# Decode attention with its eight rows written out, key copies alternating between VectorE and ScalarE, and the prompt's norm moved into rows 1 to 4

## The chip, the cores and the metric

The kernel runs on one core of a Trainium2 chip. The metric is the device time of one launch in microseconds (us), the median of three runs. One further execution was taken by the hardware profiler; all rows below are of that one, with times from the start of its span. TensorE appears in the rows as PE (its weight loads as PEld), VectorE as DVE, ScalarE as ACT, GpSimd as POOL and SyncE as SP.

## What is computed

One inference step of a decoder with two layers, on 512 prompt tokens and 64 sample tokens (eight sequences, "rows" below, with eight new tokens each). Each layer has two feed-forward parts and between them three parallel branches; one of the branches is a differential attention. For the sample tokens it attends to 1024 cached keys per sequence, in eight pages of 128, and to the new tokens:

```
s = einsum('bqhd,bkhd->bhqk', q, k) * DH_C ** -0.5 - slopes * dist      # 8 maps = 4 heads x 2
p = softmax(s);  attn = p[:, :, 0] - lam * p[:, :, 1]
o = einsum('bhqk,bkhe->bqhe', attn, v)
o = rms_norm(o, subln_w, 1e-5) * (1 - lam_init)                          # over the 128 values of a head
```

The last line is applied to prompt tokens and sample tokens alike.

## The kernel before

The program is a loop over the two layers, and in it a series of stages with a barrier between them: first feed-forward, projections, prompt attention, sample attention, a second projection, the recurrence, the merge of the branches, second feed-forward. Only `sample_attention` (line 1034) is touched by the diff. It finds the prompt's attention results, not yet normed, in `y[:, 8:12, 0:512]` (one plane of 128 partitions for each of four heads) and writes the 64 sample columns behind them; then it norms all 576 columns of each head.

The stage is one block in which each engine has its own list of instructions; named steps on semaphores order them (`Q` for TensorE, `A` for ScalarE, `V` for VectorE, `G` for GpSimd; with a `t` for the counters inside the loop). The eight rows are worked in a hardware loop of two turns with four rows each (`NU = 4`).

For one row b the work is this. SP loads eight key pages and eight value pages, with two sets of buffers for each; the page numbers are read into SP's registers before (`page_numbers`), and rows 0 and 1 have their keys from the stage before. TensorE turns the keys (`turn_keys`, line 1127): eight groups of four transposes, group n into PSUM tile `E[n % 2]`, so that a group waits for the copy of the group two before it. The copies into `kt` are made by ScalarE for groups 0 to 4 and 6 (line 1201) and by VectorE for groups 5 and 7 (line 1264). GpSimd lays the row's queries out in `qs`. TensorE makes the scores (line 1137, new tokens 1140) into `D[0]` and `D[1]`; VectorE scales them and adds the position terms (line 1268), finds the maximum and negates it; ScalarE takes Exp (line 1215); VectorE makes reciprocals and combines the two maps' weights in `e1`; TensorE turns the weights (line 1156) into `E[0]`; ScalarE copies them to `at` (line 1221); TensorE multiplies with the values (line 1170, "pv"); ScalarE copies the result (`rows`), TensorE turns it back (line 1146), ScalarE puts it into `y` (line 1208).

TensorE's order within a turn of the loop looks one row ahead:

```
turn_keys(0); scores(0)
for u in range(NU):
    if u + 1 < NU: turn_keys(u + 1)
    (wait weights u)  turn u
    if u: back(u - 1)
    if u + 1 < NU: scores(u + 1)
    (wait turned u)   pv u
back(NU - 1)
```

At the turn of the loop, between rows 3 and 4, there is no look-ahead. ScalarE copies row u + 1's keys behind the Exp of row u, but for u = 0 copies four of them ahead of it. VectorE first waits for three small tables that ScalarE's queue loads at the start (position terms and `comb`), and computes `e0` from them (line 1255), before any of its other work.

Behind the loop comes the norm: for each of the four heads a square of 576 columns (line 1237, ScalarE), a sum over partitions by matmuls with ones (line 1178), Ln and Exp (lines 1245, 1248) for the reciprocal root, a product with the plane (line 1292) and a scaling (line 1294) on VectorE, with two buffers each.

Of the kernel before, what the change touches and what calls it, by code (L numbers as in the profile page):

```python
# [170 lines left out]
class Core:  # L171
# [862 lines left out]
    def sample_attention(self, l, proj, y, vtok, tile):  # L1034
        nc, io = self.nc, self.io
        A, V, Q, G = self.stage_steps("sample")
        At, Vt, Qt, Gt = self.stage_steps("sample", True)
        KB, n_at, NU = 4 * NT, HC * TS, 4
        kt_at = tile.at[0]
# [15 lines left out]
        places = []  # L1055
        places += self.early_pages()
        for a, b in ((self.r0 + 4 * KB, self.r0 + 8 * KB), (self.ring, self.r0), (tile.at[0], LIMIT)):
            places += range(a, b - 4 * DB + 1, 4 * DB)
# [3 lines left out]
        who = lambda n: (At, Vt)[n in (5, 7)]  # L1062

        with nc.Block() as block:
            @block.sync
            def _(sp):
                ck = io["cache_k"].rearrange("l g t m d -> t (l g) (m d)")
                cv = io["cache_v"].rearrange("l g t m d -> t (l g) (m d)")
                pool_n = io["cache_k"].shape[1]
                def page_loads(page, src, pages, loaded):  # L1070
                    for j in range(NPG):
                        sp.dma_start(pages[j][:], src[:, ds(l * pool_n + page[j], 1), :].rearrange("t a n -> t (a n)"))\
                          .then_inc(loaded, 16)
# [12 lines left out]
            def _(pool):  # L1086
                self.credits(pool, (At, Vt, Qt, Gt))
                G.own(pool)
                G.did(pool.memset(qs[:], 0.0), "zero")
                for s in range(2):  # L1090
                    pool.memset(self.junk[:, 13 + s:14 + s], 0.0).then_inc(kload[s], 16 * NPG)
                G.own(pool)

                with pool.Fori(0, NB // NU) as t:
                    Gt.loop(t)
                    for u in range(NU):
                        if u:
                            Qt.wait(pool, f"scores{u - 1}", t)
                        else:
                            Qt.wait(pool, f"scores{NU - 1}", t - 1)  # L1100
                        for hf in range(2):
                            r = slice(64 * hf, 64 * hf + 64)
                            Gt.own(pool)
                            Gt.did(pool.tensor_copy(qs[r, :, hf * TS:hf * TS + TS],
                                                    proj[r, 12:16, ds(t * (NU * TS) + (u * TS + TP), TS)]),
                                   f"q{u}" if hf else None)
                Gt.end(NB // NU)

            @block.tensor
            def _(pe):  # L1110
                with pe.Fori(0, NB // NU) as t:
                    Qt.loop(t)

                    def turn_keys(u):
                        s = u % 2
                        for n in range(2 * CB):
                            hf, c = divmod(n, CB)
                            if n == 0:
                                pe.wait_ge(kload[s], t * (16 * NPG * NU // 2) + 16 * NPG * (u // 2 + 1))
                            if n >= 2:  # L1120
                                who(n - 2).wait(pe, f"kt{u}_{n - 2}", t)
                            elif u:
                                who(n + 6).wait(pe, f"kt{u - 1}_{n + 6}", t)
                            else:
                                who(n + 6).wait(pe, f"kt{NU - 1}_{n + 6}", t - 1)
                            for j in range(4):
                                tr = pe.transpose(self.E[n % 2][:, 0, j * P:(j + 1) * P],
                                                  kp[s][hf * 4 + j][:, c * P:(c + 1) * P], self.ident[:])
                            Qt.did(tr, f"kturn{u}_{n}")

                    def scores(u):
                        Gt.wait(pe, f"q{u}", t)
                        At.wait(pe, f"kt{u}_6", t)
                        Vt.wait(pe, f"kt{u}_7", t)
                        for hf in range(2):
                            for c in range(CB):
                                pe.matmul(self.D[0][strip(c), hf, :], qs[:, c, :], kt[:, c, hf * 512:(hf + 1) * 512],
                                          start=True, stop=True)
                        for c in range(CB):
                            mm = pe.matmul(self.D[1][strip(c), 0, 0:NS], qs[:, c, :], proj[:, 16 + c, TP:NT],  # L1140
                                           start=True, stop=True)
                        Qt.did(mm, f"scores{u}")

                    def back(u):
                        At.wait(pe, f"rows{u}", t)
# [1011 lines left out]
```

## Time and profile before

| what | us |
|---|---|
| median of three runs | 4049.2 (4043.1 to 4051.12) |
| the profiled execution's own time | 4044.38 |
| its span, first to last instruction | 4042.6 |
| PE busy in the span | 3667.5 (91%) |
| DVE busy | 1566.5 (39%) |
| ACT busy | 1156.3 (29%) |
| POOL busy | 369.9 (9%) |
| first Exp of the sample stage, layer one and two, from the span's start | 826.21 and 2813.02 |

The busy shares are means over all stages. A timeline row has the start, the time it spans, engine, source line, operation, what it writes and reads, the count of instructions merged into it, and in brackets the idle time ahead of it with what ended it; an engine name with q (SPq) is its queue of DMA issues. A row of the grouped view has line, engine, operation, shapes and count, then total busy time and mean nanoseconds of one, then idle time ahead. The granted clock is a share of TensorE's 2.4 GHz: 1.00 is that level, 0.50 is 1.2 GHz.

### The profile page before, as it was taken

How to read it: one execution, taken by the hardware profiler on the slowest of the kernel's cores; microseconds unless marked ns; L12 is line 12 of the kernel's file. 1: busy time of each engine (PE TensorE's matmuls, PEld its weight loads, DVE VectorE, ACT ScalarE, POOL GpSimd, SP SyncE). 2: the span in 40 equal slices, each digit the busy share in tenths (PEclk: the TensorE clock that was granted, in tenths of full speed). 3: DMA queues.
4: the chain of work that ended last, by engine and by line, in shares of the span. 5: the costliest groups of instructions: out<-in, count | busy, mean ns of one | idle time of the engine just before them, and what ended most of it. 6: DMA issues, size and time to landing. Idle time of an engine off the chain costs nothing. (4 is left out here: it accounts for less than half of the span.)

```text
span 4042.6 us, 81476 instructions
## 1 busy us (share of the span) xinstructions
PE 3667.5 (91%) x32956; PEld 3439.9 (85%) x32956; DVE 1566.5 (39%) x2280; ACT 1156.3 (29%) x1829; POOL 369.9 (9%) x602
## 2 busy tenths in 40 slices
PE   6999899888899988999989998997888998989997
PEld 5999898756877788999989997986687777989997
DVE  4332423523544454333343334244244444543333
ACT  2222222333332342222232222133323233322222
POOL 0000003300233200000000000033002331000000
PEclk9999999978999999999989999998889899999998
DMA  2232323372211152222222323234621111422322
GB/s 78 74 87 80 94 74 105 100 260 88 63 33 33 30 167 68 83 83 83 63 79 76 88 76 90 83 107 138 229 73 46 33 44 59 153 65 73 88 77 66
DMA packets 524937, 352.84 MB, mean 87 GB/s; under 512 B 33314, under 2 KB 474572, under 8 KB 523954
## 3 DMA queue, kind: packets, MB, share of 16 engines
q1 hardware_dynamic: 503214, 342.64, 27.8%
q10 hardware_dynamic: 21508, 7.28, 0.7%
q8 instruction: 142, 2.33, 0.2%
q14 instruction: 73, 0.60, 0.0%
HBM read 321.34 MB, written 28.51 MB: 87 GB/s over the span
## 5 line engine op out<-in xcount | busy, mean ns | idle before, releaser
L299 PE MATMUL dense<-h_hi,whi 128*128 128x288 f32 x4032 | 1205.0, 299 | 64.9 <-DVE h_lo L445 58.0
L300 PE MATMUL dense<-h_lo,whi 128*128 128x288 f32 x4032 | 1196.5, 297 | 0.0
L301 PE MATMUL dense<-h_hi,wlo 128*128 128x288 f32 x4032 | 1191.9, 296 | 0.0
L283 DVE TENSOR_TENSOR wlo<-raw,whi 128x1024 fp32r<-128x1024 f32 (+1 forms) x444 | 518.0, 1167 | 1388.1 <-ACT whi L279 1387.9
L279 ACT ACTIVATE whi<-raw 128x1024 fp32r<-128x1024 f32 (+1 forms) x444 | 450.1, 1015 | 1528.8 <-PE dense L301 1457.1
L299 PEld LDWEIGHTS dense<-h_hi,whi 128*128 128x128 f32 x4032 | 761.6, 189 | 72.7 <-issue 60.4
L301 PEld LDWEIGHTS dense<-h_hi,wlo 128*128 128x128 f32 x4032 | 766.3, 190 | 0.0
L300 PEld LDWEIGHTS dense<-h_lo,whi 128*128 128x128 f32 x4032 | 763.9, 189 | 0.0
L299 PE MATMUL dense<-ffn_a_hi,whi 128*128 128x288 f32 x1408 | 416.8, 296 | 0.0
L300 PE MATMUL dense<-ffn_a_lo,whi 128*128 128x288 f32 x1408 | 415.4, 295 | 0.0
L301 PE MATMUL dense<-ffn_a_hi,wlo 128*128 128x288 f32 x1408 | 413.9, 294 | 0.0
L331 PE MATMUL dense<-h_hi,whi 128*128 128x288 f32 x768 | 262.0, 341 | 10.2 <-DVE wlo L317 10.2
L301 PEld LDWEIGHTS dense<-ffn_a_hi,wlo 128*128 128x128 f32 x1408 | 265.2, 188 | 0.0
L300 PEld LDWEIGHTS dense<-ffn_a_lo,whi 128*128 128x128 f32 x1408 | 264.2, 188 | 0.0
L299 PEld LDWEIGHTS dense<-ffn_a_hi,whi 128*128 128x128 f32 x1408 | 263.7, 187 | 0.0
L332 PE MATMUL dense<-h_lo,whi 128*128 128x288 f32 x768 | 230.3, 300 | 0.0
L333 PE MATMUL dense<-h_hi,wlo 128*128 128x288 f32 x768 | 229.8, 299 | 0.0
L269 POOL MEMSET junk<- 128x1 f32 x104 | 4.3, 99 | 2412.6 <-POOLq L262 2412.6
L331 PEld LDWEIGHTS dense<-h_hi,whi 128*128 128x128 f32 x768 | 147.7, 192 | 32.9 <-issue 18.2
L332 PEld LDWEIGHTS dense<-h_lo,whi 128*128 128x128 f32 x768 | 148.7, 194 | 3.9 <-issue 1.4
L333 PEld LDWEIGHTS dense<-h_hi,wlo 128*128 128x128 f32 x768 | 148.3, 193 | 0.0
L299 PE MATMUL dense<-y_hi,whi 128*128 128x288 f32 x384 | 118.7, 309 | 31.5 <-DVE y_lo L1985 21.8
(343 smaller groups left out, 4796.9 us busy)
## 6 DMA issues: line engine op xcount, KB each, us to landing
raw<-in_w_in_dram SPq DMA_DIRECT2D x124, 512.0 KB, 3.9
raw<-in_ffn_w_gate_dram SPq DMA_DIRECT2D x88, 512.0 KB, 3.8
raw<-in_ffn_w_up_dram SPq DMA_DIRECT2D x88, 512.0 KB, 3.8
page<-in_cache_v_dram SPq DMA_DIRECT2D x128, 256.0 KB, 5.5
raw<-in_ffn_w_down_dram SPq DMA_DIRECT2D x64, 384.0 KB, 3.3
page<-in_cache_k_dram SPq DMA_DIRECT2D x96, 256.0 KB, 4.0
raw<-in_ffn_w_down_dram SPq DMA_DIRECT2D x64, 320.0 KB, 3.2
merge_gate<-gates_scratch SPq DMA_DIRECT2D x16, 864.0 KB, 5.2
```

Of the source, the lines that this page charges most:

```text
L269: pool.memset(self.junk[:, i:i + 1], 0.0).then_inc(s, n)
L279: act.activation(self.whi[s][:, 0:n, :], self.raw[s][:, 0:n, :], ACT.Copy).then_inc(self.w_hi, 1)
L283: dve.tensor_tensor(self.wlo[s][:, 0:n, :], self.raw[s][:, 0:n, :], self.whi[s][:, 0:n, :].bitcast(F32), ALU.subtract)\
L299: pe.matmul(o, w_hi, hi[:, c, t], start=(first and c == 0), stop=False)
L300: pe.matmul(o, w_hi, lo[:, c, t], start=False, stop=False)
L301: mm = pe.matmul(o, w_lo, hi[:, c, t], start=False, stop=(last and c == chunks - 1))
L331: pe.matmul(o, w_hi, self.h_hi[:, c, t], start=(c == 0), stop=False)
L332: pe.matmul(o, w_hi, self.h_lo[:, c, t], start=False, stop=False)
L333: mm = pe.matmul(o, w_lo, self.h_hi[:, c, t], start=False, stop=(c == KD - 1))
```

## The change

The hardware loop goes: the eight rows are written out one after another on every engine, with plain step counters, and the look-ahead runs from row to row through all eight. Key group n is copied by VectorE when n is even (from `E[0]`) and by ScalarE when n is odd (from `E[1]`), four each. VectorE copies groups 0 and 2 of the next row behind its negated maximum, ahead of its wait for Exp, and groups 4 and 6 behind the weights; ScalarE copies its four behind Exp. At the start of the stage VectorE's copies of row 0 stand behind its wait for the tables and the computing of `e0`.

The norm of the 512 prompt columns is done inside rows 1 to 4, head b - 1 in row b (`head_at`): its square on ScalarE at the end of row b - 1, its sum on TensorE between the turned keys and the turning of the weights, Ln behind ScalarE's key copies, Exp behind the output copy, product and scaling on VectorE behind the row's last key copies. The scores of the next row wait for that Ln, since the sum uses a part of `D[1]` into which the scores of the new tokens go. What is left behind the rows is one norm of the 64 sample columns of all four heads together, 256 columns. The norm's buffers move to the region of `x`, which is spilled at that time. GpSimd gives fewer starting credits. The list of places for the pages loses its last entry, which the first 32 places never reached.

```diff
-        At, Vt, Qt, Gt = self.stage_steps("sample", True)
-        KB, n_at, NU = 4 * NT, HC * TS, 4
-        kt_at = tile.at[0]
+        KB, n_at = 4 * NT, HC * TS
...
-        norm = self.region("subnorm", kt_at)
-        sq, rstd = ([norm(f"{n}{i}", [P, NT]) for i in range(2)] for n in ("sq", "rstd"))
+        norm = self.region("subnorm", self.x_at)
+        sq, rstd = norm("sq", [P, TP]), norm("rstd", [P, TP])
+        sq_s, rstd_s = norm("sq_s", [P, HC, NS]), norm("rstd_s", [P, HC, NS])
+        head_at = lambda b: b - 1 if 1 <= b <= HC else None
...
-        who = lambda n: (At, Vt)[n in (5, 7)]
+        who = lambda n: (V, A)[n % 2]
...
             def _(sp):
-                        Qt.wait(sp, f"pv{(b - 2) % NU}", (b - 2) // NU)
+                        Q.wait(sp, f"pv{b - 2}")
...
-                        Qt.wait(sp, f"kturn{b % NU}_7", b // NU)
+                        Q.wait(sp, f"kturn{b}_7")
...
             def _(pool):
-                self.credits(pool, (At, Vt, Qt, Gt))
+                for s in range(2):
+                    pool.memset(self.junk[:, s:s + 1], 0.0).then_inc(kload[s], 16 * NPG)
...
             def _(pe):
-                with pe.Fori(0, NB // NU) as t:
...
+                def scores(b):
+                    G.wait(pe, f"q{b}")
+                    V.wait(pe, f"kt{b}_6")
+                    A.wait(pe, f"kt{b}_7")
+                    if b and head_at(b - 1) is not None:
+                        A.wait(pe, f"log{head_at(b - 1)}")
...
+                turn_keys(0)
+                scores(0)
+                for b in range(NB):
+                    if b + 1 < NB:
+                        turn_keys(b + 1)
+                    V.wait(pe, f"weights{b}")
+                    h = head_at(b)
+                    if h is not None:
+                        A.wait(pe, f"sq{h}")
+                        Q.did(pe.matmul(self.D[1][:, 0, :], self.ones[:], sq[:], start=True, stop=True), f"sum{h}")
...
+                    Q.did(mm, f"turn{b}")
+                    if b:
+                        back(b - 1)
+                    if b + 1 < NB:
+                        scores(b + 1)
...
+                    Q.did(mm, f"pv{b}")
+                back(NB - 1)
+                A.wait(pe, "sq_s")
+                Q.did(pe.matmul(self.D[1][:, 0, 0:HC * NS], self.ones[:], sq_s[:].rearrange("p h t -> p (h t)"),
+                                start=True, stop=True), "sum_s")
...
             def _(act):
+                def keys(b):
+                    for n in range(1, 2 * CB, 2):
...
+                keys(0)
+                for b in range(NB):
+                    V.wait(act, f"negmax{b}")
+                    A.own(act)
+                    A.did(act.activation(S[:], S[:], ACT.Exp, bias=mx[:, 1:2], scale=1.0, accum_out=ex[:, 0:1]), f"exp{b}")
+                    if b + 1 < NB:
+                        keys(b + 1)
+                    h = head_at(b)
+                    if h is not None:
+                        Q.wait(act, f"sum{h}")
+                        if h:
+                            V.wait(act, f"scaled_y{h - 1}")
+                        A.own(act)
+                        A.did(act.activation(rstd[:], self.D[1][:, 0, :], ACT.Ln, bias=self.eps[:, 1:2], scale=1.0 / P), f"log{h}")
+                    Q.wait(act, f"turn{b}")
...
+                    if b:
+                        out(b - 1)
+                    if h is not None:
+                        A.did(act.activation(rstd[:], rstd[:], ACT.Exp, scale=-0.5), f"rstd{h}")
+                    if head_at(b + 1) is not None:
+                        h = head_at(b + 1)
+                        A.did(act.activation(sq[:], y[:, 8 + h, 0:TP], ACT.Square), f"sq{h}")
+                    Q.wait(act, f"pv{b}")
...
+                out(NB - 1)
+                A.own(act)
+                A.did(act.activation(sq_s[:], y[:, 8:12, TP:NT], ACT.Square), "sq_s")
+                Q.wait(act, "sum_s")
...
             def _(dve):
+                keys(0, (0, 2, 4, 6))
+                for b in range(NB):
+                    Q.wait(dve, f"scores{b}")
...
+                    V.did(dve.tensor_scalar(mx[:, 1:2], mx[:, 0:1], -1.0, None, ALU.mult), f"negmax{b}")
+                    if b + 1 < NB:
+                        keys(b + 1, (0, 2))
+                    A.wait(dve, f"exp{b}")
...
+                    if b + 1 < NB:
+                        keys(b + 1, (4, 6))
+                    h = head_at(b)
+                    if h is not None:
+                        yh = y[:, 8 + h, 0:TP]
+                        A.wait(dve, f"rstd{h}")
+                        V.did(dve.tensor_tensor(rstd[:], rstd[:], yh, ALU.mult))
+                        V.own(dve)
+                        V.did(dve.tensor_scalar(yh, rstd[:], self.vec[:, sw:sw + 1], self.one_li[:], ALU.mult, ALU.mult),
+                              f"scaled_y{h}")
```

## Rows read from the trace of the kernel before

**Rows 1.** Timeline of ScalarE, the Exp of rows 0, 3, 4, 7; layer two 0, 7.

```profile
826.21 1.20 ACT L1215 ACTIVATE sample_S<-sample_S,sample_mx 128x1088 f32<-128x1088 f32 x1
...
870.98 1.20 ACT L1215 ACTIVATE sample_S<-sample_S,sample_mx 128x1088 f32<-128x1088 f32 x1 [0.53 <-DVE sample_mx L1277]
...
894.38 1.20 ACT L1215 ACTIVATE sample_S<-sample_S,sample_mx 128x1088 f32<-128x1088 f32 x1
...
939.22 1.20 ACT L1215 ACTIVATE sample_S<-sample_S,sample_mx 128x1088 f32<-128x1088 f32 x1 [0.53 <-DVE sample_mx L1277]
...
2813.02 1.20 ACT L1215 ACTIVATE sample_S<-sample_S,sample_mx 128x1088 f32<-128x1088 f32 x1
...
2924.68 1.20 ACT L1215 ACTIVATE sample_S<-sample_S,sample_mx 128x1088 f32<-128x1088 f32 x1 [0.52 <-DVE sample_mx L1277]
```

**Rows 2.** Timeline of all engines, one row at full clock in the second layer.

```profile
2828.65 1.20 ACT L1215 ACTIVATE sample_S<-sample_S,sample_mx 128x1088 f32<-128x1088 f32 x1
...
2830.62 4.24 PE L1127 MATMUL extra<-ident,page 128*128 128x128 f32 x24 [1.41 <-ACT sample_kt L1201]
...
2834.70 2.10 PE L1156 MATMUL extra<-sample_e,sample_S 128*128 128x32 f32 x18
...
2836.99 1.92 PE L1137 MATMUL dense<-sample_kt,sample_qs 128*32 128x512 f32 x16
...
2837.43 0.20 ACT L1208 ACTIVATE y<-dense 128x32 f32 x1
...
2839.09 1.23 DVE L1268 SCALAR_TENSOR_TENSOR sample_S<-dense,sample_past 128x1024 f32<-128x1024 f32 x1 [3.41 <-PE dense L1140]
...
2842.07 1.20 ACT L1215 ACTIVATE sample_S<-sample_S,sample_mx 128x1088 f32<-128x1088 f32 x1 [0.53 <-DVE sample_mx L1277]
```

**Rows 3.** Timeline of the norm behind the loop, first layer, its ends and first sums.

```profile
949.80 1.25 ACT L1237 ACTIVATE subnorm_sq<-y 128x576 f32<-128x576 f32 x2
...
950.54 4.21 PE L1178 MATMUL dense<-subnorm_sq,ones 128*128 128x288 f32 x8 [1.17 <-ACT subnorm_sq L1237]
...
960.55 0.58 DVE L1294 TENSOR_SCALAR y<-subnorm_rstd,vec,one_li 128x576 f32<-128x576 f32 x1
```

**Rows 4.** Timeline of SP's DMA queue: the key loads of rows 4 and 5.

```profile
856.88 3.99 SPq L1072 DMA_DIRECT2D page<-in_cache_k_dram  x8
...
870.61 4.02 SPq L1072 DMA_DIRECT2D page<-in_cache_k_dram  x8
```

**Rows 5.** The page's DMA issues: KB each, median us to landing.

```profile
page<-in_cache_k_dram SPq DMA_DIRECT2D x8, 256.0 KB
```

**Rows 6.** Groups of instructions in the first layer's stage, shapes kept apart.

```profile
L1201 ACT ACTIVATE sample_kt<-extra 128x512 f32<-128x512 f32 x48 | 28.7, 597 | 24.0 <-PE extra L1127 23.4
...
L1264 DVE COPY sample_kt<-extra 128x512 f32<-128x512 f32 x16 | 11.1, 692 | 42.9 <-PE extra L1127 42.9
...
L1292 DVE TENSOR_TENSOR subnorm_rstd<-subnorm_rstd,y 128x576 f32<-128x576 f32 x4 | 3.0, 758 | 14.6 <-ACT subnorm_rstd L1248 14.6
...
L1294 DVE TENSOR_SCALAR y<-subnorm_rstd,vec,one_li 128x576 f32<-128x576 f32 x4 | 2.3, 579 | 0.1
```

**Rows 7.** Stretches: length, busy PE, PEld, DVE, ACT, POOL; granted clock, DMA share, GB/s.

```profile
811.20:819.50 8.30, 7.48 (x32) 6.00 (x32) 0.94 (x2) 4.79 (x7) 0.41 (x2) 0.50 0.28 100
...
819.70:823.00 3.30, 2.43 (x28) 1.00 (x28) 0.88 (x2) 0.00 (x0) 0.00 (x0) 0.98 0.31 84
...
841.00:842.50 1.50, 0.00 (x0) 0.00 (x0) 0.27 (x2) 1.47 (x3) 0.00 (x0) 1.00 1.05 396
...
844.00:847.00 3.00, 3.00 (x13) 2.22 (x12) 0.69 (x1) 1.33 (x3) 0.00 (x0) 0.50 0.77 238
```

**Rows 8.** Timeline of the first layer's stage start, TensorE and VectorE.

```profile
813.99 5.85 PE L1127 MATMUL extra<-ident,page 128*128 128x128 f32 x24 [0.75 <-ACT sample_kt L1201]
...
815.28 0.25 DVE L1255 SCALAR_TENSOR_TENSOR sample_e<-sample_comb,nlam 128x32 f32<-128x32 f32 x1 [15.23 <-DMA sample_comb<-in_combine_dram]
...
820.71 1.92 PE L1137 MATMUL dense<-sample_kt,sample_qs 128*32 128x512 f32 x16 [0.87 <-DVE sample_kt L1264]
```

More of the change, by code:

```diff
@@ L1086, in _ @@
             def _(pool):
-                self.credits(pool, (At, Vt, Qt, Gt))
+                for s in range(2):
+                    pool.memset(self.junk[:, s:s + 1], 0.0).then_inc(kload[s], 16 * NPG)
                 G.own(pool)
                 G.did(pool.memset(qs[:], 0.0), "zero")
[L1090 to L1106, printed above, removed]
@@ L1107, in _ @@
-                Gt.end(NB // NU)
+                for b in range(NB):
+                    if b:
+                        Q.wait(pool, f"scores{b - 1}")
+                    for hf in range(2):
+                        r = slice(64 * hf, 64 * hf + 64)
+                        G.own(pool)
+                        G.did(pool.tensor_copy(qs[r, :, hf * TS:hf * TS + TS],
+                                               proj[r, 12:16, TP + b * TS:TP + (b + 1) * TS]), f"q{b}" if hf else None)
             @block.tensor
@@ new lines, in scores @@
+                def scores(b):
[4 more added lines that the diff above has]
+                        A.wait(pe, f"log{head_at(b - 1)}")
+                    for hf in range(2):
+                        for c in range(CB):
+                            pe.matmul(self.D[0][strip(c), hf, :], qs[:, c, :], kt[:, c, hf * 512:(hf + 1) * 512],
+                                      start=True, stop=True)
+                    for c in range(CB):
+                        mm = pe.matmul(self.D[1][strip(c), 0, 0:NS], qs[:, c, :], proj[:, 16 + c, TP:NT],
+                                       start=True, stop=True)
+                    Q.did(mm, f"scores{b}")
@@ L1231, in _ @@
-                At.end(NB // NU)
-                At.own(act)
-                def square(h):
-                    if h >= 2:
-                        Q.wait(act, f"sum{h - 2}")
-                    A.did(act.activation(sq[h % 2][:], y[:, 8 + h, :], ACT.Square), f"sq{h}")
-                square(0)
-                for h in range(HC):
-                    if h + 1 < HC:
-                        square(h + 1)
-                    Q.wait(act, f"sum{h}")
-                    if h >= 2:
-                        V.wait(act, f"y{h - 2}")
-                    A.did(act.activation(rstd[h % 2][:].rearrange("p (a t) -> p a t", a=2), self.D[h % 2][:, :, 0:NH], ACT.Ln,
-                                         bias=self.eps[:, 1:2], scale=1.0 / P))
-                    A.own(act)
-                    A.did(act.activation(rstd[h % 2][:], rstd[h % 2][:], ACT.Exp, scale=-0.5), f"rstd{h}")
+                def keys(b):
+                    for n in range(1, 2 * CB, 2):
+                        hf, c = divmod(n, CB)
+                        Q.wait(act, f"kturn{b}_{n}")
+                        if n == 1 and b:
+                            Q.wait(act, f"scores{b - 1}")
+                        A.own(act)
+                        A.did(act.activation(kt[:, c, hf * 512:(hf + 1) * 512], self.E[1][:, 0, :], ACT.Copy), f"kt{b}_{n}")
@@ L1287, in _, with keys @@
[L1287 to L1294 removed]
+                def keys(b, ns):
+                    for n in ns:
+                        hf, c = divmod(n, CB)
+                        Q.wait(dve, f"kturn{b}_{n}")
+                        V.own(dve)
+                        V.did(dve.tensor_copy(kt[:, c, hf * 512:(hf + 1) * 512], self.E[0][:, 0, :]), f"kt{b}_{n}")
@@ L1297, in project_shifted @@
+                ys = y[:, 8:12, TP:NT]
+                A.wait(dve, "rstd_s")
+                V.did(dve.tensor_tensor(rstd_s[:], rstd_s[:], ys, ALU.mult))
+                V.own(dve)
+                V.did(dve.tensor_scalar(ys, rstd_s[:], self.vec[:, sw:sw + 1], self.one_li[:], ALU.mult, ALU.mult))
     def project_shifted(self, l, z, last, tile):
```

206 lines of the change are left out of this document (63 added, 143 removed).

## The prediction

> **What bounds the kernel now.** The page first: TensorE is busy for 91% of the span, nearly all of it in dense stages that the diff does not touch. So the change is judged inside one stage, run once in each of the two layers, and I read that stage in order of time, engine by engine. The sample stage is a chain of eight rows, and the clearest clock in it is the start of the Exp of each row [rows 1]: in the first layer 826.21 for row 0, 870.98 for row 3, 894.38 for row 4, 939.22 for row 7. Three rows with look-ahead take 44.8 us, 14.9 a row; the step from row 3 to row 4, where the loop turns and nothing of row 4 is prepared, takes 23.4. From Exp 0 to Exp 7 are 113.0 us, and 111.7 in the second layer.
>
> One row at full clock shows what a row waits for [rows 2]. Exp starts at 2828.65; ScalarE is then free for key copies, and TensorE, which stood idle for 1.41 us, goes on with the transposes of the next keys at 2830.62. These 24 (six groups of four, each waiting for a copy out of one of two PSUM tiles) last until the turning of the weights starts at 2834.70, 6.05 after Exp. Then weights, scores (2836.99), VectorE's scaling and maximum (2839.09) lead to the next Exp at 2842.07, 7.37 after 2834.70. So the bound is a serial chain over all engines. Behind the loop the norm is a second chain: first square at 949.80, last scaling finished at 960.55 + 0.58 = 961.13, that is 11.3 us [rows 3].
>
> **The loop written out.** It removes the turn at row 4: that step becomes an ordinary row. Register sums in waits go too; I cost them at nothing, as no wait of the rows shows them. The page loads are ordered as before, and they are late next if rows get short. Key loads of successive rows start 13.73 us apart (856.88, 870.61) with value loads and page numbers in between on SP's queue, [rows 4], and land in a median 4.0 [rows 5]. The queue need not stop at row 4 any more: the last key load (row 7) starts three such steps after 856.88 (which is row 4's), at 898.1; its eight issues take 4.0, so it has landed by 906. Its transposes begin just ahead of Exp 6, so Exp 6 cannot come before about 906 or Exp 7 before about 919. My sum below has Exp 7 at 926, so the loads stay hidden by 7 us.
>
> **Key copies alternating.** VectorE takes the four even copies (0.692 each against 0.597 on ScalarE [rows 6]), and the first two come before its wait for Exp. Even groups can thus start at once; the first odd copy still waits for Exp: ScalarE is free 1.32 after Exp's start (2830.62 less 2828.65, less the 0.65 of one copy and its handover), and the copy is done at 1.92. Group 3 starts at 1.97, and groups 3 to 7 follow at 1.36 a pair (4.08 for six): group 7 starts at 1.97 + 2 x 1.36 = 4.69, and with its own 0.56 the weights are turned from 5.25 instead of 6.05. That gains 0.8 a row. Rows 0 and 4 had part of their copies ahead of Exp before and gain less.
>
> A row without norm at full clock is then 5.25 + 7.37 = 12.6. From the other side: the mean row of before, with all its slow stretches, less 0.8 is 14.1. Which one holds depends on the clock.
>
> **The clock.** Its granted value was 0.50 (the 1.2 GHz level) between 844 and 847, right after TensorE had stood idle between 841.0 and 842.5 waiting for the copies behind Exp [rows 7]. That gap of some 1.9 us shrinks to two of about 0.7 and 0.4, since VectorE's first copy needs no Exp. The full-clock row above had a gap of 1.41 and stayed fast. So I take a row without norm at 13.2, nearer the fast end.
>
> The Trainium skill (page "TensorE: Matmul & The Clock Gate", section "Part 4: PE-mode transpose") says that the full clock does not engage for transposes on this engine; by that every row's key turning would pull the clock down, and the rows would cost 14.1 and more. This trace disagrees: between 811.2 and 819.5 the engine did nothing but 32 transposes at 0.50, and from 819.7 it was granted 0.98 [rows 7].
>
> **The norm inside rows 1 to 4.** Each of these rows gets a square, Ln, Exp (ScalarE), a sum over partitions (TensorE), a product and a scaling (VectorE) on 512 columns. The sum stands between the key transposes and the turning of the weights, on the chain. Eight records, two heads of 576 columns, took 4.21 us [rows 3], which I take as the price at the 1.2 GHz level: 1.87 for one head of 512 columns, and half of it, 0.94, at 2.4 GHz. Ln waits for it, and the score matmuls and the copies of the turned weights are queued behind Ln; but turning the weights takes 2.0 us on TensorE meanwhile (2834.70 to the transpose ahead of 2836.99) and a copy of 512 columns 0.6, so Ln is covered; without that cover it would cost 0.7 a row. Exp comes after the output copy (2837.43 + 0.20): 2837.63, done near 2838.25 at a copy's price, then 8/9 of 0.758 and 0.579 on VectorE [rows 6]: 2839.45, where the scaling of the next scores could start at 2839.09. So 0.4 more at full clock; with scores at the low clock it hides. Squares fall into ScalarE's wait for the value product, free. A row with norm is 12.6 + 0.94 + 0.4 = 14.0 at best, 14.1 + 1.87 = 16.0 at worst; I take 14.6.
>
> Seven steps (rows 0, 5, 6 without, 1 to 4 with): 3 x 13.2 + 4 x 14.6 = 98.0; bounds 93.8 and 106.3. Gain: 113.0 - 98.0 = 15.0 and 111.7 - 98.0 = 13.7, together **28.7** (12 to 37).
>
> **What stays of the norm.** The sample tokens' 256 columns: six steps one after another. Below: a quarter of today's chain, 2.8. Above: five steps at no more than the 0.76 of a 576-column product plus 2.1 for a head's sum, 5.9. Scaled by columns I take 3.5, so each layer gains 11.3 - 3.5 = 7.8, together **15.6** (10.8 to 17.0). The second layer is taken like the first.
>
> **The front.** A new wait: VectorE copies group 0, but its queue first waits for the three tables, and its first operation started at 815.28 [rows 8]. Copy 0 then ends at 815.53 + 0.69 = 816.22, and TensorE's six further groups, 5.85 us for 24 at the low clock, end at 822.1 instead of 819.8; scores start near 822.8 instead of 820.71. Of that 2.1 I charge 1.6, since ScalarE no longer has copies of row 1 queued ahead of Exp 0: twice, **-3.2** (bounds -0.6 and -4.2).
>
> **Sum.** 28.7 + 15.6 - 3.2 = 41.1 us. The profiled execution took 4044.4 (span 4042.6 and 1.8 around it), so it would become 4003; the median of the three runs is 4049.2 (4043.1 to 4051.1), which gives 4008. I forecast **4006**, from a base of 4047 between the two. With all bounds together the gain is 19 to 53.
>
> **Rivals.**
> *The clock keeps falling in every row.* For it: the rows between 844 and 847; against it: the shorter gaps. Rows at 14.1 and 16.0 leave 6.7 + 5.4 = 12.1 from the loop: 12.1 + 15.6 - 3.2 = 24.5, so 4022. This is also what the skill's rule on transposes would give.
> *The clock holds throughout.* Rows of 12.6 and 14.0 leave 19.2 + 17.9 = 37.1 from the loop: 37.1 + 15.6 - 3.2 = 49.5, so 3998; the key loads above allow no much shorter rows.
> *The norm's steps delay the rows more.* VectorE waits for the norm's Exp ahead of the next scaling, and ScalarE's copies wait behind Ln. If each of the eight norm rows loses 2 us more than I charge, 16 are lost: 4022.
> *Key pages become the bound.* For it: SP's queue is nearly as long per row as my rows; against it: the 7 us in hand. If they land more than 7 us later than shown, rows follow the queue's 13.7; the six rows without norm grow by 0.5, so 4009, inside the forecast's own range.
> *Slower than before.* One mechanism: TensorE stays at 1.2 GHz through the loop. In the row at full clock it stood idle for 1.41 of 13.42; twice the remaining 12.0, less 3 because transposes at the low clock take 0.975 a group and not twice 0.68, is 21 a row, 22.9 with norm: 155 instead of 113, so some 72 us slower, 4119. It decides once the mean row exceeds (113.0 + 7.8 - 1.6) / 7 = 17.0. Against it: today's mean is 14.9 with more idle time.
>
> **Chances.** Forecast (3999 to 4014) 0.53; clock falling 0.19; clock holding 0.15; norm delaying 0.08; slower 0.03; 0.02 for no change at all. Each case spreads some 6 us about its time. The range has to take in the forecast and most of its two neighbours, 3998 and 4022: 3994 to 4024 leaves out the outer parts of both and the last two, about 2 in 10. A run of this kernel tells 0.2% (8 us) from no change: every case but the last two is beyond it, which gives faster 0.93, same 0.04, slower 0.03.
>
> **What would show it.** Right: Exp 3 to Exp 4 near 14.6 instead of 23.4; 98 from Exp 0 to Exp 7; VectorE's first key copy right behind the negated maximum; squares, Ln and Exp of 512 columns inside rows 1 to 4 and about 3.5 us of 256 columns behind the loop; Exp 0 some 1.6 later after the stage's start. Wrong: a TensorE wait for key pages; granted clock at 0.5 in most rows; VectorE's scaling released by its own norm and not by the scores; or any other stage changed in length.

## The result, and the profile after

The median of four runs each went from 4047.4 (4043.1 to 4051.1) to **3989.8 us** (3989.5 to 3990.8), a ratio of 0.9857 [0.9843, 0.9872]. Two later sets of the same kernel, taken beside the experiments, gave 3994.3 (3987.0 to 3998.6) and 3992.7 (3985.9 to 3996.4), with ratios of 0.9857 and 0.9859. The forecast was 4006, its range 3994 to 4024; the nearest case was the rival "the clock holds throughout" with 3998.

Timeline of ScalarE, the Exp of each row in the first layer, and of the first and last in the second; they answer to [rows 1]:

```profile
828.36 1.21 ACT L1196 ACTIVATE sample_S<-sample_S,sample_mx 128x1088 f32<-128x1088 f32 x1 [5.14 <-DVE sample_mx L1255]
841.60 1.20 ACT L1196 ACTIVATE sample_S<-sample_S,sample_mx 128x1088 f32<-128x1088 f32 x1 [0.52 <-DVE sample_mx L1255]
855.22 1.21 ACT L1196 ACTIVATE sample_S<-sample_S,sample_mx 128x1088 f32<-128x1088 f32 x1 [0.75 <-DVE sample_mx L1255]
...
896.09 1.21 ACT L1196 ACTIVATE sample_S<-sample_S,sample_mx 128x1088 f32<-128x1088 f32 x1 [0.75 <-DVE sample_mx L1255]
908.63 1.20 ACT L1196 ACTIVATE sample_S<-sample_S,sample_mx 128x1088 f32<-128x1088 f32 x1 [0.52 <-DVE sample_mx L1255]
921.17 1.20 ACT L1196 ACTIVATE sample_S<-sample_S,sample_mx 128x1088 f32<-128x1088 f32 x1 [0.52 <-DVE sample_mx L1255]
...
2787.87 1.21 ACT L1196 ACTIVATE sample_S<-sample_S,sample_mx 128x1088 f32<-128x1088 f32 x1 [5.14 <-DVE sample_mx L1255]
2880.57 1.20 ACT L1196 ACTIVATE sample_S<-sample_S,sample_mx 128x1088 f32<-128x1088 f32 x1 [0.52 <-DVE sample_mx L1255]
```

Every row with the norm takes 13.62 us (841.60 to 855.22), every later one without it 12.54 (896.09 to 908.63). The first step, from Exp 0 to Exp 1, has no norm and takes 13.24 and 13.12. From Exp 0 to Exp 7 are 92.81 and 92.70 us, where it was 113.0 and 111.7. The same stretches as windows, first of the changed kernel, then of the one before (length; busy PE, PEld, DVE, ACT, POOL; granted clock; DMA share; GB/s):

```profile
828.40:921.20 92.80, 79.56 (x1028) 57.95 (x1028) 46.37 (x78) 39.08 (x82) 3.10 (x12) 0.98 0.85 300
2787.90:2880.60 92.70, 79.56 (x1028) 57.88 (x1028) 46.37 (x78) 39.09 (x82) 3.11 (x12) 0.98 0.87 302
```

```profile
826.20:939.20 113.00, 93.27 (x1009) 65.77 (x1008) 32.09 (x56) 38.10 (x79) 2.49 (x12) 0.80 0.73 251
2813.00:2924.70 111.70, 92.22 (x1009) 66.65 (x1008) 32.09 (x56) 38.12 (x80) 2.48 (x12) 0.82 0.73 253
```

The granted clock rose from 0.80 and 0.82 to 0.98. Row by row, it is 1.00 in the last six steps of each layer, where the kernel before has 1.00 in two of its fourteen steps. In the first step it is still 0.87 in both layers, 0.50 between 832.0 and 834.1: TensorE had waited 2.75 there for a key copy, which VectorE makes only behind the maximum of row 0. The window of this step, and its wait in TensorE's timeline:

```profile
828.40:841.60 13.20, 11.71 (x146) 9.12 (x146) 5.97 (x10) 4.90 (x10) 0.42 (x2) 0.87 0.80 282
...
829.17 0.66 PE L1112 MATMUL extra<-ident,page 128*128 128x128 f32 x4 [2.75 <-DVE sample_kt L1243]
```

So the low level of [rows 7] is gone from all rows but the first. One row with the norm, timeline of TensorE (the last line is of row 5, without norm) and of VectorE, beside [rows 2]:

```profile
842.42 0.66 PE L1112 MATMUL extra<-ident,page 128*128 128x128 f32 x4 [0.66 <-DVE sample_kt L1243]
843.66 1.09 PE L1112 MATMUL extra<-ident,page 128*128 128x128 f32 x8 [0.59 <-ACT sample_kt L1185]
...
846.84 1.02 PE L1146 MATMUL dense<-subnorm_sq,ones 128*128 128x512 f32 x2
847.70 2.10 PE L1149 MATMUL extra<-sample_e,sample_S 128*128 128x32 f32 x18
...
849.99 1.92 PE L1124 MATMUL dense<-sample_kt,sample_qs 128*32 128x512 f32 x16
...
901.34 2.10 PE L1149 MATMUL extra<-sample_e,sample_S 128*128 128x32 f32 x18
```

```profile
841.67 0.69 DVE L1243 COPY sample_kt<-extra 128x512 f32<-128x512 f32 x1
...
851.14 0.69 DVE L1269 TENSOR_TENSOR subnorm_rstd<-subnorm_rstd,y 128x512 f32<-128x512 f32 x1 [4.21 <-ACT subnorm_rstd L1214]
851.87 0.55 DVE L1271 TENSOR_SCALAR y<-subnorm_rstd,vec,one_li 128x512 f32<-128x512 f32 x1
852.33 1.22 DVE L1247 SCALAR_TENSOR_TENSOR sample_S<-dense,sample_past 128x1024 f32<-128x1024 f32 x1
```

VectorE's first key copy starts 0.07 behind Exp (841.67), TensorE's gaps are 0.66 and 0.59 instead of 1.41, and in a row without norm the weights are turned 5.25 behind Exp (896.09 to 901.34), as forecast; with the norm the sum takes that place (846.84) and costs 847.70 - 846.84 = 0.86. VectorE's scaling (852.33) follows its own norm and not the scores.

SyncE's queue with key and value loads, TensorE's first use of the last keys, and the page's row of key loads (count, KB, median us to landing; the median was 4.0 before), beside [rows 4, 5]:

```profile
861.62 4.15 SPq L1072 DMA_DIRECT2D page<-in_cache_v_dram  x8
870.72 4.88 SPq L1072 DMA_DIRECT2D page<-in_cache_k_dram  x8
...
897.95 4.02 SPq L1072 DMA_DIRECT2D page<-in_cache_k_dram  x8
```

```profile
907.70 1.09 PE L1112 MATMUL extra<-ident,page 128*128 128x128 f32 x8
...
page<-in_cache_k_dram SPq DMA_DIRECT2D x96, 256.0 KB, 3.9
```

The norm behind the loop, answering to [rows 3], and the start of the stage, answering to [rows 8]:

```profile
931.99 0.42 ACT L1223 ACTIVATE subnorm_sq_s<-y 128x256 f32<-128x256 f32 x1
...
934.62 0.41 DVE L1277 TENSOR_SCALAR y<-subnorm_rstd_s,vec,one_li 128x256 f32<-128x256 f32 x1
```

```profile
811.90 1.97 PE L1112 MATMUL extra<-ident,page 128*128 128x128 f32 x8 [4.06 <-POOL junk L1088]
817.48 5.11 PE L1112 MATMUL extra<-ident,page 128*128 128x128 f32 x24 [3.61 <-DVE sample_kt L1243]
...
816.37 0.25 DVE L1236 SCALAR_TENSOR_TENSOR sample_e<-sample_comb,nlam 128x32 f32<-128x32 f32 x1 [15.21 <-DMA sample_comb<-in_combine_dram]
816.73 0.69 DVE L1243 COPY sample_kt<-extra 128x512 f32<-128x512 f32 x1
```

From the first square to the last scaling are 3.04 us (3.03 in the second layer, where 11.3 and 11.2 stood). In front TensorE waits 3.61 for VectorE's copy 0, which waits for the tables and `e0`.

### The profile page after: what moved, and what is told of

The parts are those of the page before. It is cut to its first block and busy times, and to the rows that moved or that the text cites. A ratio compares the mean times of both kernels' runs of the same rounds, so it can differ in the third digit from the quotient of the medians.

```text
span 3987.7 us, 80846 instructions
## 1 busy us (share of the span) xinstructions
PE 3620.1 (91%) x32944; PEld 3410.4 (86%) x32944; DVE 1589.7 (40%) x2316; ACT 1139.0 (29%) x1803; POOL 369.3 (9%) x584
```

## The experiments

One profile and several timed runs of each. Stages that the diff does not touch differ between executions of one kernel: the recurrence of the second layer took 360.1, 366.7 and 363.8 us in three profiles of the changed kernel. So edits of a few us are read from Exp to Exp, in the profile, and not from the medians. A ratio compares a run with runs of the kernel before that were taken beside it; their medians lie between 4047.6 and 4052.3. The edits are shown shortened, partly in words.

**The parts one by one.** `loop_only` has the rows written out; the copies and the norm are as before, only the places of some buffers are those of the changed kernel.

```
-with pe.Fori(0, NB // NU) as t:  for u in range(NU): ...   # waits with t
+for b in range(NB): ...                                    # waits on constants
```

> The kernel before with one part of the change alone: the eight rows written out; ScalarE still makes six of the eight key copies and the norm of all 576 columns stays behind the loop. Theory A (the idle gap of TensorE behind each Exp, while it waits for ScalarE's copies, lets the clock fall): rows stay near the 14.9 us of before, and only the turn of the loop goes, 23.4 - 14.9 = 8.5 a layer, so 17 less than before, near 4028. Theory B (the loop with its turn and its register waits brought the clock down; rows in a straight line run at full clock whatever the copies do): rows of 13.4, 7 x 13.4 = 93.8 from Exp 0 to Exp 7 instead of 113.0 and 111.7, so 37 less, near 4008.

Measured: 4015.1 (ratio 0.9915), 96.8 and 98.8 from Exp 0 to Exp 7. Neither number was met; the result lies between the two theories. In both layers together 29.1 were gained, 20.0 of them at the turn (23.40 and 24.75 became 13.83 and 14.31) and 9.1 in the other rows. Windows of two of its rows:

```profile
852.80:866.20 13.40, 11.29 (x147) 8.00 (x147) 4.58 (x8) 5.84 (x13) 0.42 (x2) 1.00 0.84 295
880.00:895.50 15.50, 13.12 (x155) 9.90 (x155) 4.58 (x8) 5.81 (x12) 0.41 (x2) 0.89 0.92 315
```

Rows at 1.00 take 13.4 to 13.8; the one at 0.89 takes 15.5. So with the old copies six of the fourteen steps stood at 1.00 once the rows were written out (four in the first layer, two in the second), instead of two, and the others did not. TensorE also waited for key pages here, four times in the first layer, 7.1 us in all.

`split_6_2` is the changed kernel with the old division of the copies.

```
-who = lambda n: (V, A)[n % 2]
+who = lambda n: (A, V)[n in (5, 7)]
```

> The changed kernel with the old division of the key copies (0, 1, 2, 3, 4, 6 on ScalarE, 5 and 7 on VectorE); rows written out and norm inside rows 1 to 4 as changed. Theory A (gap behind Exp lets the clock fall): rows without norm near 14.9 instead of 12.54, rows with norm 16 to 16.8 instead of 13.62, so (3 x 2.4 + 4 x 2.8) x 2 = 37 above the changed kernel, near 4026, granted clock in the rows near 0.8. Theory B (the clock holds in any written-out rows): only the longer chain of 0.8 a row is lost, 11, near 4001, granted clock near 0.98.

Measured: 4014.0 (0.9903 [0.9885, 0.9921]), 104.2 and 102.9 from Exp 0 to Exp 7 at a clock of 0.87 and 0.90. The clock fell, as theory A said and theory B did not, but about half as far: 4014.0 lies in the middle between 4026 and 4001, and rows with norm took 14.4 to 15.7. Two of the fourteen steps stood at 1.00. The window of the first layer's rows:

```profile
825.30:929.50 104.20, 87.38 (x1016) 64.47 (x1016) 36.67 (x64) 44.97 (x91) 3.10 (x12) 0.87 0.77 269
```

`norm_behind` is the changed kernel with the norm put back behind the loop.

```
-rows 1 to 4: sum (TensorE), Ln, Exp, square (ScalarE), product, scaling (VectorE), 512 columns
-behind: the same once for 256 columns
+behind: for h in range(4): the same with 576 columns, two buffers
```

> The changed kernel with the norm put back behind the loop (four heads of 576 columns with two buffers each). Theory A (alternating copies keep the clock up by themselves): seven rows of 12.54 are 87.8 from Exp 0 to Exp 7 instead of 92.8, and 11.3 instead of 3.0 behind the loop: 3.3 a layer longer, near 3996. Theory C (the sum of the norm, more work for TensorE in rows 1 to 4, helps to keep the clock up): rows 1 to 4 fall back to 14 or more, seven rows take 94 to 97, near 4010, granted clock in them below 0.9.

Measured: 4006.2 (0.9902). From Exp 0 to Exp 7 are 89.2 in the first layer and 91.8 in the second, at a clock of 0.98 and 1.00, and the shortest rows behind the first step take 12.53. Theory C fell: the clock held without the norm's matmuls. The time is 10 above theory A's; 5.4 of that lie in the rows (181.0 for 2 x 87.8), the rest is not placed. What stretched single rows was neither theory's; timeline of TensorE in two such rows:

```profile
2847.60 1.09 PE L1111 MATMUL extra<-ident,page 128*128 128x128 f32 x8 [3.02 <-DMA page<-in_cache_k_dram]
...
2860.93 1.09 PE L1111 MATMUL extra<-ident,page 128*128 128x128 f32 x8 [1.66 <-DMA page<-in_cache_k_dram]
```

TensorE waits for key pages, 3.2 us in the first layer and 7.5 in the second. Rows of 12.5 are shorter than the pace at which pages come. Read together from Exp 0 to Exp 7, both layers added, the rows written out gave 29.1, the alternating copies a further 195.6 - 181.0 = 14.6, and the norm inside the rows lengthens these by 185.5 - 181.0 = 4.5 and takes 16.5 from behind the loop.

**Is it TensorE's gap?** `copies_behind_exp` keeps the alternation and takes away only its early start.

```
 negmax b
-keys(b + 1, (0, 2))
 wait exp b; weights b
-keys(b + 1, (4, 6))
+keys(b + 1, (0, 2, 4, 6))
```

> The changed kernel with VectorE's copies 0 and 2 moved behind its wait for Exp, so that no key copy starts before Exp has ended; the copies still alternate. Theory A (the gap behind Exp lets the clock fall): a gap of TensorE of some 1.9 us stands in each row again, the granted clock of the loop falls from 0.98 to some 0.8 and a row takes 14 to 15 us: 14 to 28 above the changed kernel, 4004 to 4018. Theory B (the clock holds in any written-out rows): the copies start 1.0 later, a row grows by 0.7 to 1.0, so 10 to 14 above, 4000 to 4004, at a granted clock near 0.98.

Measured: 4021.6 (0.9936), above the 4018 at the end of theory A's range; 103.9 and 109.4 at clocks of 0.93 and 0.84, with three of fourteen steps at 1.00. Two rows with norm, the windows and TensorE's timeline:

```profile
871.10:885.90 14.80, 11.43 (x149) 8.44 (x149) 7.11 (x12) 6.33 (x14) 0.56 (x2) 1.00 0.86 299
885.90:901.70 15.80, 12.77 (x149) 9.65 (x149) 7.12 (x12) 5.82 (x13) 0.56 (x2) 0.89 0.88 303
```

```profile
873.70 1.09 PE L1112 MATMUL extra<-ident,page 128*128 128x128 f32 x8 [2.69 <-DVE sample_kt L1243]
...
888.50 1.09 PE L1112 MATMUL extra<-ident,page 128*128 128x128 f32 x8 [2.68 <-DVE sample_kt L1243]
889.94 3.54 PE L1112 MATMUL extra<-ident,page 128*128 128x128 f32 x16 [0.35 <-DVE sample_kt L1243]
```

Both rows have the same gap (2.69 and 2.68). The first kept the clock and took 14.80; in the second 16 transposes took 3.54, and the row 15.80. So the later copies cost 14.80 - 13.62 = 1.2 a row, and a fall of the clock 1.0 more. `gap_filled` fills most of this gap with work that serves nothing (1.05 us are left, in the row at 856.5):

```
 transposes of group 1
+wait scaled b
+15 x transpose(ident) -> D[0]
 transposes of group 2 (wait copy 0)
```

> The kernel of copies_behind_exp, in which TensorE stands idle for 2.46 us in each row behind Exp, with 15 transposes of the identity put into that gap; their results go to a PSUM place that nobody reads before it is overwritten, and the dependencies of the row stay as they are. Theory A (it is the idle gap that lets the clock fall): the granted clock of the loop goes from 0.93 and 0.84 back to 0.98, all rows take what the rows of copies_behind_exp at 1.00 took, 13.72 without norm and 14.80 with it, 100.4 from Exp 0 to Exp 7 instead of 103.9 and 109.4: 12 less, near 4009. Rival D (the rows are longer for the later copies themselves, the clock follows): no change or longer, 4021 or more.

Windows of a row with and one without norm, and of the first layer's rows:

```profile
856.50:871.30 14.80, 13.06 (x167) 10.07 (x165) 7.12 (x12) 6.34 (x14) 0.56 (x2) 1.00 0.89 289
900.90:914.60 13.70, 11.96 (x163) 9.45 (x161) 5.97 (x10) 4.59 (x11) 0.41 (x2) 1.00 0.71 262
...
827.30:928.30 101.00, 87.88 (x1122) 68.11 (x1120) 46.38 (x79) 39.03 (x81) 3.08 (x12) 0.98 0.80 276
```

All rows behind the first step are 14.80 or 13.72, at 1.00, as theory A said, in both layers: 101.0 and 101.0 instead of 103.9 and 109.4, at 0.98 with the first step. The median, 4018.0, fell by 3.6 and not by 12. In the two profiles the rows differ by 11.3 and the spans by 1.9; the recurrence, which the edit doesn't touch, took 3.2 and 2.5 longer in this one, Exp 0 of the first layer came 2.1 later, and 1.6 I have not placed. `split_6_2_filled` does the same to the old division:

> The kernel of split_6_2 (six key copies on ScalarE, norm in rows 1 to 4) with 12 transposes of the identity in TensorE's gap of 1.9 us in rows 1 to 6; dependencies unchanged. Theory A: rows 5 and 6 take 13.36 and rows 1 to 4 take 14.44 as its rows at full clock did, near 99 from Exp 0 to Exp 7 instead of 104.2 and 102.9, at a granted clock near 0.97: some 9 less, near 4005 to 4007, and times that lie close together. Rival D: no change, 4014.

Measured: 3999.4 (0.9871 [0.9849, 0.9893]), 99.2 and 99.5 at 0.97, rows of 14.44 (one of 14.7 a layer) and 13.36, all at 1.00 behind the first step, whose gap the edit leaves as it was (0.76 and 0.77). The window of the first layer's rows:

```profile
826.10:925.30 99.20, 89.90 (x1088) 64.83 (x1088) 36.68 (x64) 45.06 (x92) 3.10 (x12) 0.97 0.83 288
```

From Exp 0 to Exp 7 both layers together lost 207.2 - 198.6 = 8.5, close to the 9 expected. The medians differ by 14.7, but the intervals of the two ratios overlap, and the second layer's recurrence, which the edit leaves alone, was 4.5 shorter. Both runs put the falls of the clock on the idle gap: nearly the same chain with most of the gap filled keeps the full clock, twelve steps of fourteen at 1.00 instead of three and two. Not every such gap brings a fall, though: it stayed away in the row at 871.1, and in the row of `norm_behind` with the wait of 3.02. What decides that is left open.

The filler consists of transposes. The Trainium skill (page "TensorE: Matmul & The Clock Gate", section "Part 4: PE-mode transpose") says that the full clock does not engage for them, since they do not count as busy work in the same way; by that, filling the gap with them would have changed nothing. Here it held the clock at 0.98.

**What paces the key pages?** Both kernels are `norm_behind` with less to load: four value pages of eight, or half of the columns of all eight.

```
-page_loads(page[0], cv, vp[b % 2], vload[b % 2])
+page_loads(page[0], cv, vp[b % 2], vload[b % 2], 4)         # norm_behind_v4
+page_loads(page[0], cv, vp[b % 2], vload[b % 2], DB // 2)   # norm_behind_vhalf: columns 0 to 255
```

> The kernel of norm_behind, whose rows of 12.5 us TensorE interrupts to wait for key pages, with only four of the eight value pages of a row loaded (the value product takes each of them twice, so the output differs). SyncE's queue has four issues less, some 2 us a row, and a quarter of the bytes is gone. If the pace of key pages comes from SyncE's queue (page numbers, then eight key issues, then eight value issues, one after another: 13.3 us a row): no wait for pages, rows of 12.53 throughout, 87.5 from Exp 0 to Exp 7 in both layers, near 3997. If the pages are not what ends these rows: as norm_behind, 89.2 and 91.8.

> The kernel of norm_behind with all eight value pages issued, but half of each (256 of 512 columns; heads 2 and 3 are computed with the values of heads 0 and 1, so the output differs). A quarter of the bytes is gone and the number of issues stays. If SyncE's queue sets the pace by its issues and page numbers: waits for key pages stay, 89 to 92 from Exp 0 to Exp 7. If the bytes set it (293 to 312 GB/s in these rows): no waits, 87.5, as with four pages.

Four issues less: no wait for pages, rows of 12.53, 88.4 and 88.5 (the first step was longer), 4003.9 in two runs. As few bytes at eight issues: waits of 2.7 and 4.0 a layer remain, 88.5 and 89.5, 3995.1 in two runs. So the issues in SyncE's queue are the pace, and the bytes have a smaller part in it (the waits were 3.2 and 7.5). The two medians go the other way round from the rows; 7.8 of the difference lie between Exp 7 of the first and Exp 0 of the second layer (1883.0 and 1875.2), a stretch that consists almost wholly of stages that neither edit touches.

**Is there something left?** `changed_again` is the changed kernel beside the next three, `copies_first` puts VectorE's wait for the tables behind its copies of row 0, `exp_early` the norm's Exp right behind its Ln, and `front_and_exp_early` has both.

```
-dve.wait_ge(tables, 48); e0          # copies_first
 keys(0, (0, 2, 4, 6))
+dve.wait_ge(tables, 48); e0
 Ln h                                 # exp_early
+Exp h (rstd)
 copies of the turned weights; out
-Exp h (rstd)
```

> The changed kernel as it stands, beside the next three on the same chip: 3990, rows of 13.62 and 12.54 from Exp to Exp in both layers, Exp 0 some 16.6 behind the start of the stage.

> The changed kernel with VectorE's wait for the three tables and its first operation (e0) put behind its four copies of row 0. In the changed kernel TensorE stands idle for 3.6 us in the front because copy 0 comes only after e0. If that wait is what the front costs: copy 0 follows the first transposes, the idle time shrinks to what ScalarE's copy 1 sets (its table load ends 3.0 ahead of where TensorE went on), Exp 0 stands some 3 earlier in each layer, 6 in all, near 3984. Rival: SyncE's queue (page numbers and value pages from the start of the stage on) now ends last, TensorE waits for key pages in later rows and half or more is given back, 3987 to 3990.

> The changed kernel with the norm's Exp put right behind its Ln, ahead of the copies of the turned weights. Theory: a row with norm is 1.08 longer than one without because of the sum over partitions (0.86) and of VectorE's two norm steps, which end 0.2 after the scores; with Exp earlier they are done before the scores, and the rows go from 13.62 to 13.4: 8 rows, 1.8 less, 3988. Rival: the copies of the turned weights come later, the value product with them, and rows stay at 13.6 or grow.

> Both edits, copies_first and exp_early: if they add, near 3982. The last key load of a layer landed some 5.7 ahead of its use in the changed kernel; the edits take 3.9 of that. If key pages are late nevertheless, rows 5 to 7 are longer than 12.54 with TensorE waiting for pages, and the time stays near 3985.

Measured: 3994.3, 3998.8, 4000.5, 3996.8. None of the three edits made the whole time shorter, where 3982 to 3990 were expected of them; their ratios (0.9875, 0.9877, 0.9865) are not told apart from that of `changed_again` (0.9857 [0.9841, 0.9874]). From Exp to Exp they tell more. `exp_early` has rows of 13.39 and 12.53, as expected. `copies_first` has Exp 0 at 824.52, 3.4 earlier than beside it, and Exp 7 at 920.90, where `changed_again` has 920.62. Its TensorE:

```profile
814.49 4.26 PE L1112 MATMUL extra<-ident,page 128*128 128x128 f32 x20 [0.19 <-ACT sample_kt L1185]
...
839.98 5.36 PE L1112 MATMUL extra<-ident,page 128*128 128x128 f32 x24 [4.05 <-DMA page<-in_cache_k_dram]
```

The front lost its gap, and the whole gain was given back as a wait for key pages (4.05), with a granted clock of 0.81 in that row. In the second layer Exp 0 is 3.5 earlier in the stage and Exp 7 only 0.4. With both edits these waits were 8.2 and 6.5 us a layer. The rows of the changed kernel thus end within some 2 us of where SyncE's queue lets them. The 5.7 in the last expectation is the time from the end of the last key issues to their use (901.97 to 907.70); with a median landing of 3.9 only 1.8 were left.

The last three runs relieve that queue, on top of both edits: `pages_reordered` reads the page numbers of row 1 later, `pages_relieved` also has ScalarE issue two of the eight value pages while it waits for the maximum, `pages_relieved_late` while it waits for the value product.

```
 # pages_relieved_late, ScalarE, row b
 squares of the next head
+for j in (6, 7): dma_start(vp[(b + 1) % 2][j], page j of row b + 1)
 wait pv b; rows b
```

> The kernel of front_and_exp_early with SyncE's queue reordered at its start: the page numbers of row 1 are read only after the key loads of row 2 (before them in the changed kernel). If SyncE's queue as such sets the pace (page numbers, eight key issues, eight value issues, 13.3 us a row): the keys of row 2 are issued 4.9 earlier, those of row 3 and later as before; the wait for them in rows 1 and 2 goes, but later rows wait, Exp 7 stays near 920 in the first layer: 3992 to 3997. If only the start of the queue was late: all waits go, Exp 7 near 917, 3986 to 3990.

> As pages_reordered, and two of the eight value pages of rows 1 to 7 are issued by ScalarE while it waits for the negated maximum (5.1 idle a row in the changed kernel), so that SyncE's queue has two issues of 0.5 less in a row: 12.3 instead of 13.3. If SyncE's issues set the pace: no wait of TensorE for key pages, rows 13.4 and 12.53 as in exp_early with the Exp 0 of copies_first (824.5): Exp 7 near 916 in the first layer, some 4 a layer less than the changed kernel, 3983 to 3987. If the bytes set the pace (300 GB/s in these rows): waits stay as in front_and_exp_early, near 3997. Rival: ScalarE's two issues and their page numbers come in the way of Exp, rows grow by 0.5 to 1, 3993 to 3998.

> As pages_relieved, but ScalarE issues the two value pages while it waits for the value product (3.1 idle in each row of the changed kernel; the two page numbers and two issues took 1.9 in pages_relieved), and not ahead of Exp, where they moved ScalarE's key copies later and reopened a gap of 2.0 in TensorE. Theory (SyncE's issues set the page pace, TensorE's gap the clock): rows of 13.39 and 12.53 with no wait for pages, Exp 0 at 824.3, Exp 7 near 916, 3983 to 3988. Rival: the copies of rows still come later and the product of the next rows with them; rows stay above 13.6 and the clock falls as before.

> The changed kernel as it stands, beside pages_relieved_late on the same chip: 3990 to 3994, Exp 7 near 921 in the first layer.

`pages_reordered`: 3990.9 (0.9859; 3992 to 3997 were expected), Exp 7 at 921.3 in the first layer with 6.1 of page waits; the pace holds, as its first case said. `pages_relieved`: 4013.5 (0.9911); its rival's reason, but far beyond the rival's 3993 to 3998. ScalarE's queue and TensorE:

```profile
837.36 1.39 ACTq L1199 DMA_DIRECT2D page<-in_cache_v_dram  x2
838.86 1.20 ACT L1203 ACTIVATE sample_S<-sample_S,sample_mx 128x1088 f32<-128x1088 f32 x1 [1.91 <-DVE sample_kt L1245]
...
840.91 4.26 PE L1113 MATMUL extra<-ident,page 128*128 128x128 f32 x20 [1.98 <-ACT sample_kt L1186]
```

No page wait, but Exp and ScalarE's copies come behind the two issues, TensorE's gap is 1.98 again, and rows with norm of 15.7 to 15.9 at 0.89 stand beside one of 14.8 at 1.00 in each layer. Moved to ScalarE's other idle time the issues cost nothing:

```profile
823.60 1.20 ACT L1197 ACTIVATE sample_S<-sample_S,sample_mx 128x1088 f32<-128x1088 f32 x1 [5.14 <-DVE sample_mx L1260]
836.69 1.20 ACT L1197 ACTIVATE sample_S<-sample_S,sample_mx 128x1088 f32<-128x1088 f32 x1 [0.52 <-DVE sample_mx L1260]
850.08 1.20 ACT L1197 ACTIVATE sample_S<-sample_S,sample_mx 128x1088 f32<-128x1088 f32 x1 [0.52 <-DVE sample_mx L1260]
...
902.79 1.20 ACT L1197 ACTIVATE sample_S<-sample_S,sample_mx 128x1088 f32<-128x1088 f32 x1 [0.52 <-DVE sample_mx L1260]
915.33 1.20 ACT L1197 ACTIVATE sample_S<-sample_S,sample_mx 128x1088 f32<-128x1088 f32 x1 [0.53 <-DVE sample_mx L1260]
```

Rows of 13.39 and 12.53 behind the first step, page waits of 0.6 and 0.4, Exp 7 5.4 earlier than in `changed_third` (920.77). The median is 3988.1 (0.9854 [0.9831, 0.9877]) beside 3992.7 (0.9859 [0.9835, 0.9884]): some 5 a layer by the rows, not told apart by the whole time.

## Why the prediction was wrong, step by step

- **The clock: the step that failed.** "So I take a row without norm at 13.2, nearer the fast end", and 14.6 with norm in the same way: 0.6 above full clock in every row. Behind the first step no row lost anything to the clock: 12.54 and 13.62, at 1.00. The loop gave 20.2 + 19.0 = 39.2 and not 28.7, beyond even its fast bound of 37; of the missing 10.5 the price kept for the clock is 12 x 0.6 = 7.2, and most of the rest is the norm's rows at full clock, 8 x (14.0 - 13.62) = 3.0. The reason was right (the gap behind Exp shrinks to "about 0.7 and 0.4"; 0.66 and 0.59 came), and the two filled runs show that the gap counts; the term was mis-sized, since part of the price of a fall was kept for rows that then had none. Only in the first step did the clock still fall (0.87), behind a gap of 2.75 that the prediction does not have; that this step took 13.24 and 13.12 for its 13.2 is luck.
- **The loop written out** was credited with the turn alone, 23.4 less an ordinary row. `loop_only` gained 29.1 by itself, 9.1 of it in its other rows: six of its steps stood at 1.00, where the kernel before has two. Why six steps keep the clock with the old copies, where `split_6_2` has two, is not settled.
- **Key copies**: right to 0.01 (5.25); a row without norm at full clock was worked out as 12.6 and took 12.54.
- **The norm inside the rows**: 0.94 + 0.4 was charged, 13.62 - 12.54 = 1.08 came: the sum 0.86, and the 0.22 that are left for VectorE's steps, which `exp_early` takes away (13.39). "VectorE's scaling released by its own norm" was listed as a sign of error; it is so, for those 0.2.
- **The norm behind the loop**: 3.04 for 3.5; gain 16.5 for 15.6.
- **The front**: Exp 0 came 1.03 and 0.83 later in the stage, 1.9 for 3.2.
- **The sum**: 39.2 + 16.5 - 1.9 = 53.8, and the profiled execution fell by 4044.4 - 3989.5 = 54.9. From the base of 4047 that is 3993, just below the range; its lower end left no room for the fast rival (3998, the right case by its reason) with norm, front and rows all a little better.
- **Key pages** "stay hidden by 7 us", with Exp 7 not "before about 919". The limit was about right, and the rows came close to it, to 1.8 instead of 7: the last key load was issued until 901.97, its median landing is 3.9, and TensorE used it at 907.70. `copies_first` shows that next to nothing more was to be had from the front alone.
- **The slow rivals**: no row stood at 1.2 GHz throughout, and no norm delay of 2 us came.

## What to carry to other kernels

A gap of TensorE costs more than its length when the clock can fall behind it, so order other engines' work by what ends that gap first, and move issues and waits into idle time elsewhere; the same two DMA issues a row made the rows 23 us longer, both layers together, ahead of Exp (medians 4013.5 and 3988.1), and not longer in another wait of ScalarE. When a term is "full clock" or "low clock", forecast both cases and not a price between them. Before making a front or a row shorter, compare it with the pace of the queue that feeds it: here the last keys had landed some 2 us ahead of their use, and a gain beyond that came back as a wait.

## What was not expected of the hardware

Two gaps of the same length (2.69 and 2.68) in neighbouring rows with the same instructions left TensorE at 1.00 once and at 0.89 once. Work that serves nothing, put into such a gap, made the rows of a kernel 8.5 us shorter (207.2 to 198.6 in both layers; medians 4014.0 and 3999.4). Reading eight page numbers into SyncE's registers, all that the program has at that place besides a wait that was over, takes about as long as issuing eight loads: between the end of one row's value issues and the next key issues lie 870.72 - (861.62 + 4.15) = 4.95 us, the key issues take 4.0 to 4.9.
